# Second copies of the high keys by DMA within SBUF, and each head's result scaled by ScalarE

### What does this kernel compute?

```python
def reference(x, mem, ...):                      # 1024 tokens, width 1024, float32
    m = _rmsnorm(mem, g_mem)
    x = x + _hybrid_mixer(_rmsnorm(x, g_mix), w_in, b_forget, w_out)
    x = x + _cross_attention(_rmsnorm(x, g_xattn), m, w_xq, w_xk, w_xv, w_xo)
    x = x + _sq_relu_mlp(_rmsnorm(x, g_mlp), w_up, w_down)
    return _rmsnorm(x, g_final)

def _hybrid_mixer(h, w_in, b_forget, w_out):     # 16 heads of 64: 8 forgetting (fox), 8 dilated
    qa, ka, va, qf, kf, vf, gate = split(h @ w_in)
    log_f = log_sigmoid(gate + b_forget)
    ya = _dilated_attention(qa, ka, va)          # softmax(q k^T / 8 + bias) v, in windows
    yf = _forgetting_attention(qf, kf, vf, log_f)
    return concat([ya, yf]) @ w_out
```

### What does the change do?

"K twice" is no longer an event of ScalarE. GpSimd starts two DMAs for each chunk, one for each head of the pair, that copy partitions 0 to 63 of `k_hh` to partitions 64 to 127, after the first copies are written (`k_hi`). They count up one of two semaphores, by the parity of the pair, and the scores wait for it. GpSimd starts them between its low parts of the key weights. The multiplication of each head's result by the reciprocal of its row sum moves from VectorE to ScalarE, by way of a new semaphore `inv_done`; the reciprocal stays on VectorE. Buffers that waited for the second copies to have read `k_scaled` now wait for `k_hi`.

```diff
-    ev += [("copy", G_Q + 1), ("w", U_K + 1), ("qT",), ("Ks", 0), ("K", 0), ("K twice", 0)]
-    return ev + [("Ks", 1), ("K", 1), ("K twice", 1), ("Ks", 2)]
+    ev += [("copy", G_Q + 1), ("w", U_K + 1), ("qT",), ("Ks", 0), ("K", 0)]
+    return ev + [("Ks", 1), ("K", 1), ("Ks", 2)]
...
         if u == 0:
-            ev += [("w", U_K + 2), ("pT", u), ("K twice", u + 2)]
+            ev += [("w", U_K + 2), ("pT", u)]
         elif u < 13:
-            ev += [("K twice", u + 2), ("y", u - 1), ("pT", u)]
+            ev += [("y", u - 1), ("pT", u)]
         else:
-            ev += [("K twice", u + 2)] * (u == 13) + [("pT", u), ("y", u - 1)]
+            ev += [("pT", u), ("y", u - 1)]
...
                 elif U_RING + 4 <= n < U_RING + 6:
                     sp.wait_ge(k_ready, 2 * PAIRS)
-                    sp.wait_ge(k_twice, 2 * PAIRS)
+                    sp.wait_ge(k_hi, 2 * PAIRS)
...
                 if h == 0:
-                    pe.wait_ge(k_twice, 2 * p + 2)
+                    pe.wait_ge(k_twice[a], 64 * (p // 2 + 1))
                     pe.wait_ge(k_ready, 2 * p + 2)
...
-                elif kind == "K twice":
-                    a, (tok, cols) = i // 2 % 2, chunk_of(i)
-                    for h in range(2):
-                        src = k_scaled[i % 2][h * HEAD:(h + 1) * HEAD, 0:tok.stop - tok.start]
-                        e = nc.scalar.activation(k_hh[a][h][HEAD:P, cols], src, ACT.Copy)
-                    e.then_inc(k_twice, 1)
+                elif kind == "y":
+                    act.wait_ge(inv_done, i + 1)
+                    act.wait_ge(y_folded, i + 1)
+                    col = pair_col(i // 2, HALF, 0) + i % 2 * HEAD
+                    copy(y[:, col:col + HEAD], psO[:, i % 2, HALF - HEAD:HALF], y_out, row_inv[:, i % 2:i % 2 + 1])
...
-            lows(U_K + 1, len(UNITS))
+
+            def second_copies(i):
+
+                a, (_tok, cols) = i // 2 % 2, chunk_of(i)
+                pool.wait_ge(k_hi, i + 1)
+                for h in range(2):
+                    pool.dma_start(k_hh[a][h][HEAD:P, cols].bitcast(f32), k_hh[a][h][0:HEAD, cols].bitcast(f32)).then_inc(k_twice[a], 16)
+
+            lows(U_K + 1, U_K + 2)
+            second_copies(0)
+            second_copies(1)
+            for p in range(1, PAIRS):
+                second_copies(2 * p)
+                lows(U_K + p + 1, U_K + p + 2)
+                second_copies(2 * p + 1)
...
                     if i >= 2:
-                        dve.wait_ge(k_twice, i - 1)
+                        dve.wait_ge(k_hi, i - 1)
...
-                    link(nc.vector.reciprocal(row_inv[:, j], row_sum[:, j]))
-                    dve.wait_ge(y_folded, i + 1)
-                    col = pair_col(i // 2, HALF, 0) + i % 2 * HEAD
-                    nc.vector.tensor_scalar(y[:, col:col + HEAD], psO[:, i % 2, HALF - HEAD:HALF], row_inv[:, j], None, ALU.mult).then_inc(y_out, 1)
+                    if i >= 2:
+                        dve.wait_ge(y_out, i - 1)
+                    nc.vector.reciprocal(row_inv[:, j], row_sum[:, j]).then_inc(inv_done, 1)
```

More of the change, by code:

```diff
@@ L406, in hybrid_layer @@
         g_done, g_out_act, g_out_dve = sem("g_done"), sem("g_out_act"), sem("g_out_dve")
-        k_hi, k_twice, k_ready = sem("k_hi"), sem("k_twice"), sem("k_ready")
+        k_hi, k_ready = sem("k_hi"), sem("k_ready")
+        k_twice = [sem(f"k_twice{a}") for a in range(2)]
         n_sq, n_rstd, hT_hi_done, hT_lo_done = (sem(s) for s in ("n_sq", "n_rstd", "hT_hi_done", "hT_lo_done"))
@@ L421, in hybrid_layer @@
             sem(s) for s in ("qk_done", "max_done", "exp_done", "tr_done", "pv_done", "y_out"))
+        inv_done = sem("inv_done")
         pT_act, pT_dve = sem("pT_act"), sem("pT_dve")
```

### Where does the old version spend its time?

The page is one execution under the profiler, slowest core; times in us unless marked ns, Lnnn a source line. Parts: engine busy times, 40 slices in busy tenths (PEclk is TensorE's granted clock), DMA queues, the critical chain, the costliest instruction groups (busy, mean ns, idle before and its releaser), DMA issues.

```text
span 412.8 us, 5757 instructions; the slowest of 8 cores (409.3 to 412.8 us)
## 1 busy us (share of the span) xinstructions
PE 400.9 (97%) x2110; PEld 345.9 (84%) x2110; DVE 290.5 (70%) x442; ACT 289.0 (70%) x435; POOL 23.0 (6%) x19
## 2 busy tenths in 40 slices
PE   7999999999999999999999999999998999999984
PEld 7888888888888888999999998788876888888863
DVE  2656322356767667889998869885488899985874
ACT  3656647366578676889986754875565999885762
POOL 1000000004400220221000000000000000000000
PEclk9999999999999999999999999999999999999999
DMA  7999426823183102233139999999989799999701
GB/s 151 295 224 302 159 71 199 269 73 94 47 233 70 51 6 54 52 105 105 53 108 240 313 250 304 300 304 325 351 268 306 246 304 325 313 318 337 274 14 51
DMA packets 57939, 81.16 MB, mean 197 GB/s; under 512 B 6264, under 2 KB 31176, under 8 KB 57768
## 3 DMA queue, kind: packets, MB, share of 16 engines
q1 hardware_dynamic: 57784, 80.73, 64.8%
q0 software_dynamic: 128, 0.07, 0.1%
HBM read 80.19 MB, written 0.89 MB: 196 GB/s over the span
## 4 chain that ended last, share of the span: by engine, by line
PE 85%; DMA 6%; DVE 4%; ACT 3%; issue 2%; SPq 0%; ACTq 0%; DVEq 0%
PE psG L720 18%; PE psO L974 5%; PE psG L617 5%; PE psG L618 5%; PE psG L619 5%; DMA raw<-in_w_down 5%; PE psO L754 3%; PE psS L743 3%; DVE w_lo L1285 3%; PE psG L960 2%; PE psG L958 2%; PE psG L959 2%; PE psG L785 2%; PE psG L786 2%; PE psG L787 2%; PE psO L804 2%
## 5 line engine op out<-in xcount | busy, mean ns | idle before, releaser
L1285 DVE TENSOR_TENSOR w_lo<-raw,w_hi 128x1024 fp32r<-128x1024 f32 (+1 forms) x119 | 139.3, 1210 | 38.1 <-ACT w_hi L1022 37.9
L1022 ACT ACTIVATE w_hi<-raw 128x1024 fp32r<-128x1024 f32 (+1 forms) x127 | 128.5, 1046 | 32.0 <-DMA raw<-in_w_in 15.6
L720 PE MATMUL psG<-hT_hi,w_hi 128*128 128x512 f32 (+1 forms) x128 | 46.7, 365 | 0.0
L720 PE MATMUL psG<-hT_hi,w_lo 128*128 128x512 f32 (+1 forms) x128 | 45.7, 357 | 0.0
L720 PE MATMUL psG<-hT_lo,w_hi 128*128 128x512 f32 (+1 forms) x128 | 45.6, 356 | 0.0
L1261 POOL TENSOR_TENSOR w_lo<-raw,w_hi 128x1024 fp32r<-128x1024 f32 x8 | 19.6, 2451 | 166.3 <-ACT w_hi L1022 166.2
L1127 ACT ACTIVATE k_hh<-k_scaled 64x512 fp32r<-64x512 f32 (+1 forms) x32 | 18.1, 564 | 15.1 <-DVE k_scaled L1396 14.7
L958 PE MATMUL psG<-w_hi,aT_hi 128*128 128x512 f32 x64 | 25.2, 394 | 1.1 <-issue 1.1
L720 PEld LDWEIGHTS psG<-hT_hi,w_lo 128*128 128x128 f32 x128 | 24.0, 188 | 2.5
L720 PEld LDWEIGHTS psG<-hT_lo,w_hi 128*128 128x128 f32 x128 | 24.1, 188 | 2.2
L720 PEld LDWEIGHTS psG<-hT_hi,w_hi 128*128 128x128 f32 x128 | 24.1, 188 | 2.2
(11 more groups left out here) (240 smaller groups left out, 907.0 us busy)
## 6 DMA issues: line engine op xcount, KB each, us to landing
raw<-in_w_up SPq DMA_DIRECT2D x32, 512.0 KB, 13.0
raw<-in_w_down SPq DMA_DIRECT2D x32, 512.0 KB, 14.3
raw<-in_w_in SPq DMA_DIRECT2D x23, 512.0 KB, 7.0
xT<-in_xT SPq DMA_DIRECT2D x16, 256.0 KB, 8.2
x_nat<-in_x SPq DMA_DIRECT2D x8, 512.0 KB, 6.0
raw<-in_w_out SPq DMA_DIRECT2D x8, 512.0 KB, 12.3
raw<-in_w_xv SPq DMA_DIRECT2D x8, 512.0 KB, 14.6
raw<-in_w_xq SPq DMA_DIRECT2D x8, 512.0 KB, 17.6
```

Source lines behind the costliest of these rows:

```text
L720: mm = nc.tensor.matmul(dst, w[:, tile(k)], h[:, k, tok], start=(r == 0), stop=(r == 3 * KT - 1))
L1022: nc.scalar.activation(dst, src, ACT.Copy, scale=scale).then_inc(done, 1)
L1285: nc.vector.tensor_tensor(dst, src, hi.bitcast(f32), ALU.subtract).then_inc(done, 1)
```

### How fast was the old version?

| what | before |
|---|---|
| time, median of 3 runs | 414.58 us (413.19 to 416.89) |
| profiled execution, time | 414.75 us |
| its span, slowest core (3) | 412.8 us |
| TensorE matmul busy | 400.9 us (97%) |
| VectorE / ScalarE busy | 290.5 / 289.0 us (70% each) |
| GpSimd busy | 23.0 us (6%) |
| L1133, ScalarE, second copies of the high keys | x32, 18.0 us, 563 ns each |
| L1127, ScalarE, first copies of the high keys | x32, 18.1 us, 564 ns each |
| HBM read | 80.19 MB, 196 GB/s over the span |
| granted TensorE clock | 0.996 to 0.999 of full speed |

### What happened to the run time?

The edit cost 6.6% of the run time.

The kernel after takes 441.44 us (median of 6 runs, 440.93 to 441.52) beside 414.27 us of the kernel before on the same chip: a ratio of 1.0659, 95% interval 1.0638 to 1.0679, so 27 us or 6.6% slower. In some executions one die ran at a lower clock and the time was some per cent longer; all ratios leave those out, but the median of 414.27 us still holds one slow run of 468.34 us, and is 413.97 us without it.

What follows compares the result with a forecast made beforehand. The prediction took TensorE to be the limit in the attention and summed -0.5 (gain) + 1.5 (last pair) + 0.5 (first pair) to about 1.5 us, less what the weight stream gains: 415.8 us, range 412.8 to 420.0.

Steps and rivals of the forecast that it cites:

- relieving ScalarE of the copies is worth nothing: Attention: ScalarE loses 32 copies, 18.0 us in all, off TensorE's path; at most 0.5 us of gain.
- the first pair: Before the first pair's scores, beside loads: copies land up to 1 us late; 0.5 us in the sum.
- should have landed about 3 us after the high keys: Second copies: two GpSimd DMAs, the second starting some 0.7 us after the first, land about 3 us after the keys.
- the last pair: Last pair, 3.2 us from keys written to read, as the weight stream starts: copies 1 to 2 us late; 1.5 counted.
- enough: Middle dilated pair: 4.3 us between keys written and read suffices for a landing of about 3 us.
- the scaling is off the path: Attention: 16 short scalings moved from VectorE to ScalarE are not on the path of TensorE.
- The strongest way to the other side: Several pairs: copies queue behind 512 KB loads, land 3 us late; stalls some 8 us, near 422 us; no own chance.

### Why was the prediction wrong?

The prediction said 415.8 us, at most 420.0, and gave 0.20 to slower by over 1%. The time is 441.44 us. The steps that failed are the cost of the copies' landing before the first and the last pair's scores, put at 0.5 and 1.5 us, and two terms that it did not have: TensorE's clock after a wait, and the moment at which GpSimd's own work runs.

**The main cause.** TensorE now waits for the second copies of the keys in the first and in the last pair, since a DMA of 128 or 88 KB that lands in 2.1 to 2.5 us as a rule lands in 9.2 and 5.9 us beside bulk loads. With the lowered clock behind the waits that is 16.9 of the 27 us by the times of the scores in the traces; with the second copies of these two pairs alone put back on ScalarE the kernel took 1.0222 (1.0094 to 1.0351) times the time before instead of 1.0659, 18 us less. Most of the rest is a collision of GpSimd and VectorE in the pairs between: with GpSimd's low part of the weights moved ahead of the copies of a pair's first chunk the ratio was 1.0469 (1.0381 to 1.0556), some 8 us less. With both edits it was 1.0120.

**Right: relieving ScalarE of the copies is worth nothing.** The prediction said that TensorE waits for almost nothing in the attention, and counted at most 0.5 us of gain. ScalarE lost 15.6 us of busy time, and even with both edits above, where twelve of the sixteen chunks are still copied by DMA, the kernel was no faster than before.

**Wrong in size: the first pair.** "In the first pair, which also meets loads, up to 1 us", 0.5 us in the sum. Head 0 starts 8.6 us later (median of the cores), and 1.8 more come behind it. The rule "should have landed about 3 us after the high keys" came from one DMA of 32 KB issued in a quiet moment, and no row was read for this place. The trace of the kernel before has the room there, and the load on the DMA engines (the last column but one):

```profile
117.07 1.27 ACT L1127 ACTIVATE k_hh<-k_scaled 64x512 fp32r<-64x512 f32 x2 [0.87 <-DVE k_scaled L1396]
...
120.22 0.39 PE L736 MATMUL psS<-k_hh,q_hl 128*128 128x512 f32 x1
```
```profile
116.00:120.00 4.00, 4.00 (x20) 3.30 (x18) 2.37 (x4) 2.73 (x5) 0.00 (x0) 1.00 1.02 212
120.00:124.00 4.00, 4.00 (x18) 3.02 (x16) 3.20 (x5) 2.52 (x5) 0.00 (x0) 1.00 0.97 332
```

The last high keys are written at 118.34 us and read at 120.22, which leaves 1.9 us. So even a landing 3 us after the keys would have been 1.1 us late. And it had the price of landing there: two loads of 4 KB (the gains), issued in the same stretch, landed after 9.7 and 9.5 us, the 1 MB of `mT` after 9.8:

```profile
mT<-in_memT SPq DMA_DIRECT2D x1, 1024.0 KB, 9.8
...
x_gain<-in_g_xattn SPq DMA_DIRECT2D x1, 4.0 KB, 9.7
mlp_gain<-in_g_mlp SPq DMA_DIRECT2D x1, 4.0 KB, 9.5
```

That the loads are the cause was measured by holding 1.4 MB of them back until the copies had landed: the landing fell from 9.2 to 4.8 us and the wait from 9.8 to 5.0.

**Wrong in size: the last pair.** "I expect the copies to land 1 to 2 us late", 1.5 in the sum. The place was right, and the reason fits the trace: the weight stream's start, beside which the DMA share was 1.16. They landed 5.9 us after their issue instead of 2.1, TensorE waited 4.3 us, and head 14 started 5.4 us late. With the copies of this pair (and the first) back on ScalarE about 5.0 of these were gone; that it is the loads beside them here too was not tested by itself.

**Missing: the clock.** No term stood for what happens to TensorE while it waits. After the long wait its granted clock was 0.50, and the first head took 9.34 us instead of 7.58; after the last pair's wait head 14 took 6.65 instead of 5.51. Together 2.9 us. With the loads held back there were two cores on which the clock stayed at 1.00, and on these the first head took 7.6 us again.

**Missing: GpSimd's own work.** For a pair in the middle the prediction compared 4.3 us of room with 3 us of landing and said "enough". That was right: in the second chunks of the pairs 1 to 6, which the scores wait for last, they landed in 2.0 to 3.1 us, but for one of 4.4. But it looked only at the path of the data. The same edit re-timed the instruction behind the issue: GpSimd's low part of the weights moved to the moment at which VectorE computes the low part of the keys (`k_lb`), two of which then took 3.2 to 3.8 us instead of 1.0 to 1.4. The heads 1 to 13 took 8.9 us longer, and 6.8 of these went when the order of GpSimd alone was changed; of the other 2.1, 1.5 are there when only the scaling is moved.

**Wrong: the scaling is off the path.** "None of that is on the path of TensorE" counted the moved scalings in. Alone on ScalarE they do give a ratio of 0.9996 (0.9953 to 1.0040). In the whole change it is otherwise: with the scaling back on VectorE and the copies left as DMAs the kernel took 437.9 us, 3.4 less. The scaling puts a wait for VectorE ahead of ScalarE's turned probabilities (3.64 us in one head), so that a held VectorE also holds ScalarE.

**Open.** With the copies of the first and last pair back on ScalarE and GpSimd's order changed the kernel was still 1.2% (0.6 to 1.8%) slower than before, 5 us, and the attention accounts for 2.3 us of that. A small cost of the copies in every pair is not excluded. Whether the last pair's copies would land in time from another engine's queue was not tried.

The strongest way to the other side, "copies land 3 us late in several pairs", named the right kind of thing and put it at 422 us. Its shape was different: not several pairs by 3 us, but the first by 8.6 and the last by 5.4.

### What carries over to other kernels?

A copy moved from an engine to a DMA trades a known 1.0 to 1.3 us for a landing time that depended here on what else was in flight, 2.0 to 9.2 us. Price it by the slowest landing that the profile shows in the same stretch, not by one from a quiet moment, and keep the engine's copy where the distance to the reader is less. When an in-order engine is given something to issue, look at the instruction behind it in its queue: when it will now run, and which other engine it will meet then.

### What did the runs show of the hardware?

- A VectorE subtraction of two operands in SBUF (64x352, 0.5 us) that met a GpSimd subtraction over SBUF (128x1024, 2.4 us) lasted until GpSimd had ended, 2.7 to 3.2 us for the one, though the two read different tiles. The Trainium skill, SBUF — State Buffer, section on who interferes with whom, has the rule that such a pair contends; I had not thought of it, as the diff touches neither instruction.
- The landing of one and the same copy of 128 KB within SBUF went from 2.3 us to 9.2 us by the loads beside it, and was 4.8 us with 1.4 MB fewer of them in flight.
- The granted clock fell from 1.00 to 0.50 in a wait of 9.8 us, and again after one of 4.3 us (0.50 from 244 to 248 us in the kernel after), on a core whose mean is 0.97 over the span. With waits of 2.0 and 2.3 us on two other cores, in the kernel with the loads held back, it stayed at 1.00.
